# Router scores with the router weights stationary: the high and low parts side by side as one operand of 72 columns

## The chip, the cores and the metric

The kernel runs on one core of one Trainium2 chip. The metric is the time of one execution on the device in microseconds (us); of several executions the median is given. The kernel is written engine by engine: TensorE (PE in the profile, with its weight loads as PEld), VectorE (DVE), ScalarE (ACT), GpSimd (POOL) and SyncE (SP), each with its own list of instructions, tied together by semaphores.

## The reference, cut to what matters

The reference is one layer of a streaming encoder over 1024 rows of 1024 channels. The part that matters here is how a row chooses its experts:

```python
h = h + y                                     # y: the two merged branches times w_merge_out
x = rms_norm(h, norm2_g)                      # 1024 rows of 1024 channels
g_logits = x @ w_rg + b_rg                    # 4 groups
e_logits = x @ w_re + b_re                    # 32 experts
# top 1 of 4 groups, then top 2 of the 8 experts in that group, with softmax weights
# the 2048 (row, expert) pairs are sorted by expert; each expert's SwiGLU runs on its rows
```

So each row needs 36 scores: a product of 1024 rows x 1024 channels with 1024 x 36 weights, in nearly full float32 precision, since the choice of an expert hangs on it.

## The kernel before, in words

The program is a row of stages with a barrier of all engines between them: first norm, convolution branch, q/k/v, attention, merge, `residual`, `route` (the choice of experts), `experts`. The change is in `residual` alone.

Precise products are made from float32r operands, a float32 format that TensorE takes at its fast rate. Each operand is split into a high part (a rounded copy, made by ScalarE) and a low part (the difference, made by VectorE), and three matmuls are added up in PSUM. `split3` (lines 86 to 90) is that: low weights by high rows, high weights by low rows, high by high. A matmul has a stationary operand, which is loaded into the array as weights, and a moving operand that streams past it; the profile writes `out<-moving,stationary`, then the stationary operand's shape (rows*columns) and the output's (stationary columns x moving columns). Whichever operand is the stationary one, its columns become the partitions of the output.

`residual` takes the rows in 8 blocks of 128 (t = 0 to 7). For a block:

- `product(t)` on TensorE: 48 matmuls with 512 moving columns, the merge output (`rs_y` in the profile).
- `front(t)` on VectorE and ScalarE: x2 = product + x (line 1275), sum of squares (1244), root (1246), reciprocal (1278), the normed rows `rs_xn` (1283).
- `route(t)` on TensorE: 8 transposes (line 1320), so that channels lie on partitions (`rs_T`).
- `back(t)`: ScalarE makes the high part `rs_thi` of the transposed rows (1253), VectorE the low part `rs_tlo` (1290); once the scores are there VectorE adds the bias and stores them as `logits` (1292).
- `score(t)` on TensorE: 24 matmuls, 8 chunks of channels by the three products of `split3`. The rows are the stationary operand (128 columns), the router weights move (36 columns). The output `rs_l` has the rows on partitions.

TensorE's order is written by hand: product(t), score(t-2), route(t-1) for t = 1 to 7; then score(6), route(7), score(7). VectorE's order is front(t), back(t-1), and back(7) at the end. Since VectorE takes its list in order, it stands in back(t-2) until score(t-2) is through, and only then does front(t). At the end of the loop nothing is left between the steps: front(7), `rs_tlo` of block 6, score(6), route(7), `rs_thi` and `rs_tlo` of block 7, score(7), `logits` of block 7, the barrier, and then `route`, whose first steps take all eight blocks of `logits`.

Of the kernel before, what the change touches and what calls it, by code (L numbers as in the profile page):

```python
# [26 lines left out]
F32R = mybir.dt.float32r  # L27
BF16 = mybir.dt.bfloat16
I32 = mybir.dt.int32
ALU = mybir.AluOpType  # L30
ACT = mybir.ActivationFunctionType
AX = mybir.AxisListType

P = 128
BANK = 512
D = 1024
KT = D // P
SEQ = 1024
NB = SEQ // P
# [34 lines left out]
def f32(ap):  # L74

    return ap.bitcast(F32)
# [9 lines left out]
def split3(eng, out, w_hi, w_lo, x_hi, x_lo, start, stop):  # L86

    eng.matmul(out, w_lo, x_hi, start=start, stop=False)  # L88
    eng.matmul(out, w_hi, x_lo, start=False, stop=False)  # L89
    return eng.matmul(out, w_hi, x_hi, start=False, stop=stop)  # L90
# [1076 lines left out]
def residual(nc, mem, sem, ctx, io, mT, x2, logits, retired, first_raw, acc_stored):  # L1167
# [3 lines left out]
    NR = NG + NE  # L1171
# [10 lines left out]
    wr = mem.at("rs_wr", base, [P, KT, NR])  # L1182
    wr_hi = mem.at("rs_wrhi", base + 1152, [P, KT, NR], F32R)
    wr_lo = mem.at("rs_wrlo", base + 2304, [P, KT, NR], F32R)
    br = mem.at("rs_br", base + 3456, [P, NR])
    stat = mem.at("rs_stat", base + 3648, [P, 8])
    ident = io["ident"]
    py = [ctx.enter_context(nc.psum_tensor(f"rs_y{i}", [P, D], F32)) for i in range(2)]
    pT = ctx.enter_context(nc.psum_tensor("rs_T", [P, KT, P], F32))
    pl = ctx.enter_context(nc.psum_tensor("rs_l", [P, BANK], F32))  # L1190
    names = ("consts_in", "whi", "wlo", "y_done", "x2_done", "squared", "rms", "recip", "xn_done",
             "turned", "t_hi", "t_lo", "logits_mm", "logits_done", "xn_stored", "wr_hi", "wr_lo")
    (consts_in, whi, wlo, y_done, x2_done, squared, rms, recip, xn_done,
     turned, thi_done, tlo_done, logits_mm, logits_done, xn_stored, wrhi_done, wrlo_done) = (
        sem("rs_" + n) for n in names)
# [4 lines left out]
    with nc.Block() as block:  # L1200
# [22 lines left out]
        @block.gpsimd  # L1223
        def _(pool):
            for s in retired:
                pool.sem_clear(s)
            for t in range(NB):
                pool.wait_ge(xn_done, t + 1)
                pool.dma_start(io["xn"][t * P:(t + 1) * P, :], xn[t % 2][:]).then_inc(xn_stored, 16)
                pool.wait_ge(xn_stored, 16 * t + 16)  # L1230

        @block.scalar
        def _(act):
# [5 lines left out]
            act.wait_ge(consts_in, 80)  # L1239
            act.activation(wr_hi[:], wr[:], ACT.Copy).then_inc(wrhi_done, 1)  # L1240

# [20 lines left out]
        def _(dve):  # L1262
# [4 lines left out]
            dve.wait_ge(wrhi_done, 1)  # L1267
            dve.tensor_tensor(wr_lo[:], wr[:], f32(wr_hi[:]), ALU.subtract).then_inc(wrlo_done, 1)

# [18 lines left out]
            def back(t):  # L1288
                dve.wait_ge(thi_done, t + 1)
                dve.tensor_tensor(t_lo[:], pT[:], f32(t_hi[:]), ALU.subtract).then_inc(tlo_done, 1)  # L1290
                dve.wait_ge(logits_mm, t + 1)
                dve.tensor_tensor(logits[:, t, :], pl[:, 0:NR], br[:], ALU.add).then_inc(logits_done, 1)

# [7 lines left out]
        def _(pe):  # L1301
# [20 lines left out]

            def score(t):
                pe.wait_ge(tlo_done, t + 1)
                if t:
                    pe.wait_ge(logits_done, t)
                else:
                    pe.wait_ge(wrlo_done, 1)
                for k in range(KT):
                    last = split3(pe, pl[:, 0:NR], t_hi[:, k, :], t_lo[:, k, :], wr_hi[:, k, :], wr_lo[:, k, :],  # L1330
                                  k == 0, k == KT - 1)
                last.then_inc(logits_mm, 1)

            product(0)
            for t in range(1, NB):
                product(t)
                if t >= 2:
                    score(t - 2)
                route(t - 1)
            score(NB - 2)  # L1340
            route(NB - 1)
            score(NB - 1)


# [637 lines left out]
```

## Time and profile before

| | us |
|---|---|
| median of 3 runs | 2182.15 (2181.16 to 2183.52) |
| the profiled execution | 2174.88 |
| its span, first to last instruction | 2173.3 |
| TensorE busy | 2001.0 (92%) |
| VectorE busy | 1079.1 (50%) |
| ScalarE busy | 887.0 (41%) |
| GpSimd busy | 210.9 (10%) |

The profiled execution is one execution of the same program; it lies 7.27 us under the median of the runs. The residual stage runs from about 1361 us to 1506 us of the span, the choice of experts from there to about 1560 us, the experts to the end. In the page's picture of the span in 40 slices TensorE is at 9 nearly throughout; the one place where it falls to 1 is the choice of experts. `PEclk` is the granted clock of TensorE in tenths of its full speed; it falls to 5 in that place too. Start times of matmuls in a timeline tell how closely they follow each other; their lengths overlap, since matmuls are pipelined.

### The profile page before, as it was taken

Reading aid. Unit: us, or ns where it says so; the run is one execution under the profiler, and the core shown is the slowest. Engines: PE = TensorE matmul, PEld = TensorE weight load, DVE = VectorE, ACT = ScalarE, POOL = GpSimd, SP = SyncE. Lnnn points to the kernel's source line nnn. Section 1 sums busy time; section 2 is a strip of 40 time slices with the busy share of each in tenths; the row PEclk is TensorE's granted clock in tenths of the full one; section 3 lists DMA queues with packets and bytes.
Section 4 is the critical chain, followed back from the end, with each engine's and each line's share of the span. In section 5 each row is a group of like instructions: output and inputs, shape, how many; then the busy total and the mean of one; then the engine's idle time right before and its main releaser. Section 6 shows DMA issues by size and latency. Waiting matters only on the chain. (4 is left out here: it accounts for less than half of the span.)

```text
span 2173.3 us, 26780 instructions
## 1 busy us (share of the span) xinstructions
PE 2001.0 (92%) x9580; PEld 1621.8 (75%) x9580; DVE 1079.1 (50%) x1158; ACT 887.0 (41%) x1013; POOL 210.9 (10%) x231
## 2 busy tenths in 40 slices
PE   3999999999989999999999989896199999999995
PEld 3999997888868877766666667685088878888874
DVE  4322322111124442056666544333388888888883
ACT  5111112222123333234444421211187778777773
POOL 0000000000000000000000000000322232222231
PEclk9999999999999999999999999896599999999998
DMA  5643334534316645123323133431499999999995
GB/s 127 60 48 51 45 48 59 84 69 87 73 53 155 155 118 147 30 67 83 90 61 90 50 107 125 148 117 59 121 388 382 379 386 383 376 381 382 379 388 193
DMA packets 131999, 355.72 MB, mean 164 GB/s; under 512 B 16801, under 2 KB 75218, under 8 KB 107298
## 3 DMA queue, kind: packets, MB, share of 16 engines
q1 hardware_dynamic: 114530, 301.47, 45.5%
q0 software_dynamic: 17408, 53.44, 9.2%
q8 instruction: 38, 0.62, 0.1%
q14 instruction: 23, 0.19, 0.0%
HBM read 305.78 MB, written 53.29 MB: 165 GB/s over the span
## 5 line engine op out<-in xcount | busy, mean ns | idle before, releaser
L1767 DVE TENSOR_TENSOR ex_wlo<-ex_raw,ex_whi 128x2048 fp32r<-128x2048 f32 x192 | 433.1, 2285 | 89.2 <-ACT ex_whi L1703 88.4
L1703 ACT ACTIVATE ex_whi<-ex_raw 128x2048 fp32r<-128x2048 f32 x190 | 362.0, 1915 | 116.2 <-DMA ex_raw<-in_w_exp_gate_dram 54.2
L323 PE MATMUL cm_o<-h_hi,cm_wlo 128*128 128x342 f32 (+1 forms) x768 | 202.8, 359 | 4.2 <-DVE c_lo L503 4.2
L323 PE MATMUL cm_o<-h_lo,cm_whi 128*128 128x342 f32 (+1 forms) x768 | 201.4, 357 | 0.0
L323 PE MATMUL cm_o<-h_hi,cm_whi 128*128 128x342 f32 (+1 forms) x768 | 200.6, 356 | 0.0
L1064 PE MATMUL at_o<-at_pt,vx 128*128 128x512 f32 (+4 forms) x448 | 179.6, 482 | 0.0
L899 ACT ACTIVATE at_pt<-at_st 128x512 f32<-128x512 f32 (+4 forms) x224 | 101.0, 451 | 187.2 <-PE at_st L1050 146.3
L786 PE MATMUL qk_mm<-qk_wlo,h_hi 128*128 128x512 f32 (+1 forms) x416 | 167.6, 403 | 9.0 <-DVE qk_wlo L669 9.0
L313 DVE TENSOR_TENSOR cm_wlo<-cm_raw,cm_whi 128x1024 fp32r<-128x1024 f32 x48 | 58.6, 1222 | 217.3 <-ACT cm_whi L309 216.2
L787 PE MATMUL qk_mm<-qk_whi,h_lo 128*128 128x512 f32 (+1 forms) x416 | 165.5, 398 | 0.0
L788 PE MATMUL qk_mm<-qk_whi,h_hi 128*128 128x512 f32 (+1 forms) x416 | 164.2, 395 | 0.0
L323 PEld LDWEIGHTS cm_o<-h_hi,cm_wlo 128*128 128x128 f32 x768 | 136.7, 189 | 20.8 <-issue 4.6
L323 PEld LDWEIGHTS cm_o<-h_hi,cm_whi 128*128 128x128 f32 x768 | 137.0, 189 | 17.1
L323 PEld LDWEIGHTS cm_o<-h_lo,cm_whi 128*128 128x128 f32 x768 | 136.5, 189 | 17.7
L941 DVE TENSOR_REDUCE at_top<-at_s 128x1 f32<-128x352 f32 (+6 forms) x224 | 106.4, 506 | 85.0 <-PE at_s L1029 63.6
L1044 PE MATMUL at_st<-at_qa,at_ka 128*128 128x512 f32 (+4 forms) x224 | 109.3, 488 | 1.3 <-DVE at_qb L962 1.3
L88 PE MATMUL ex_pgate<-ex_whi,ex_xlo 128*128 128x512 f32 x256 | 104.8, 409 | 3.7 <-DVE ex_xlo L1772 3.6
L1025 PE MATMUL at_s<-at_ka,at_qa 128*128 128x352 f32 (+6 forms) x224 | 101.9, 455 | 2.5 <-DVE at_top L941 1.2
L88 PE MATMUL ex_pup<-ex_whi,ex_xlo 128*128 128x512 f32 x256 | 102.7, 401 | 0.0
L88 PE MATMUL ex_py<-ex_whi,ex_hlo 128*128 128x512 f32 x256 | 99.9, 390 | 2.3 <-ACT ex_y L1723 1.9
L90 PE MATMUL ex_pgate<-ex_whi,ex_xhi 128*128 128x512 f32 x256 | 101.3, 396 | 0.0
L89 PE MATMUL ex_pgate<-ex_wlo,ex_xhi 128*128 128x512 f32 x256 | 100.9, 394 | 0.0
(276 smaller groups left out, 3657.3 us busy)
## 6 DMA issues: line engine op xcount, KB each, us to landing
ex_raw<-in_w_exp_gate_dram SPq DMA_DIRECT2D x64, 1024.0 KB, 21.4
ex_raw<-in_w_exp_up_dram SPq DMA_DIRECT2D x64, 1024.0 KB, 21.3
ex_raw<-in_w_exp_down_dram SPq DMA_DIRECT2D x64, 1024.0 KB, 20.9
cm_raw<-in_w_in_dram SPq DMA_DIRECT2D x40, 512.0 KB, 8.5
qk_raw<-in_w_in_dram SPq DMA_DIRECT2D x12, 1024.0 KB, 7.8
at_ka<-ka_scratch SPq DMA_DIRECT2D x32, 260.0 KB
qa_scratch<-qk_t POOLq DMA_DIRECT2D x8, 1024.0 KB, 13.6
at_qa<-qa_scratch SPq DMA_DIRECT2D x16, 512.0 KB
```

The source lines that it names most:

```text
L88: eng.matmul(out, w_lo, x_hi, start=start, stop=False)
L90: return eng.matmul(out, w_hi, x_hi, start=False, stop=stop)
L323: last = pe.matmul(out, w[s][:, k, :], y[:, k, c], start=(k == 0 and step == 0), stop=(k == KT - 1 and step == 2))
L786: pe.matmul(mm[t % 3][0:r, :], x_hi, w_lo[:, k, :], start=(k == 0), stop=False)
L787: pe.matmul(mm[t % 3][0:r, :], x_lo, w_hi[:, k, :], start=False, stop=False)
L788: last = pe.matmul(mm[t % 3][0:r, :], x_hi, w_hi[:, k, :], start=False, stop=(k == KT - 1))
L941: dve.tensor_reduce(top3[:, i, q:q + 1], ps[p % 2][:, 0:width], AX.X, ALU.max).then_inc(max_done, 1)
L1025: pe.matmul(out, qa[s][:, rows], ka[s][:, a:a + width], start=True, stop=False)
L1044: pe.matmul(out[0:r, first:BANK], ka[s][:, keys], qa[s][:, queries], start=True, stop=False)
L1064: pe.matmul(po[c][:, first:BANK], vx[h // 8][0:r, j, h % 8 // 2, columns], pt_sb[idx % 4][0:r, first:BANK], start=(j == 0), stop=(j == QB ...
L1703: act.activation(w_hi[2 * unit + s][:], raw[par][2 * unit + s][:], ACT.Copy).then_inc(whi, 1)
L1767: dve.tensor_tensor(w_lo[par][2 * unit + s][:], raw[par][2 * unit + s][:], f32(high[:]), ALU.subtract).then_inc(wlo, 1)
```

## The change

The router weights become the stationary operand and the transposed rows the moving one. The high and low parts of the weights lie side by side in one tile `rs_wrboth` of 72 columns per chunk of channels. A chunk takes two matmuls in place of three: all 72 columns by the high rows (128 moving columns), which gives high by high in 36 partitions of the output and low by high in 36 others, and the 36 high columns by the low rows, added onto the first 36 partitions. So `score` has 16 matmuls.

The scores now lie with the experts on partitions, in two parts. VectorE copies the 72 x 128 block out of PSUM (`rs_bypart`), and one matmul more, `add_parts`, has this copy as its stationary operand and a 72 x 36 matrix of zeros and ones as its moving one (`rs_fold`): it turns the scores back and adds the two parts. It is in plain float32, not float32r. GpSimd makes `rs_fold` at the stage's start. VectorE adds the bias to what `add_parts` leaves in another place of the same PSUM bank.

```diff
--- before.py
+++ after.py
@@ -1180,18 +1180,22 @@
     sq = mem.at("rs_sq", base + 20480, [P, D])
     base += 24576
     wr = mem.at("rs_wr", base, [P, KT, NR])
-    wr_hi = mem.at("rs_wrhi", base + 1152, [P, KT, NR], F32R)
-    wr_lo = mem.at("rs_wrlo", base + 2304, [P, KT, NR], F32R)
+    wr_both = mem.at("rs_wrboth", base + 1152, [P, KT, 2 * NR], F32R)
     br = mem.at("rs_br", base + 3456, [P, NR])
     stat = mem.at("rs_stat", base + 3648, [P, 8])
+    by_part = mem.at("rs_bypart", base + 4096, [2 * NR, P])
+    fold = mem.at("rs_fold", base + 9536, [2 * NR, NR])
+    wr_hi, wr_lo = wr_both[:, :, 0:NR], wr_both[:, :, NR:2 * NR]
     ident = io["ident"]
     py = [ctx.enter_context(nc.psum_tensor(f"rs_y{i}", [P, D], F32)) for i in range(2)]
     pT = ctx.enter_context(nc.psum_tensor("rs_T", [P, KT, P], F32))
     pl = ctx.enter_context(nc.psum_tensor("rs_l", [P, BANK], F32))
     names = ("consts_in", "whi", "wlo", "y_done", "x2_done", "squared", "rms", "recip", "xn_done",
-             "turned", "t_hi", "t_lo", "logits_mm", "logits_done", "xn_stored", "wr_hi", "wr_lo")
+             "turned", "t_hi", "t_lo", "logits_mm", "logits_done", "xn_stored", "wr_hi", "wr_lo",
+             "by_part", "folded", "fold")
     (consts_in, whi, wlo, y_done, x2_done, squared, rms, recip, xn_done,
-     turned, thi_done, tlo_done, logits_mm, logits_done, xn_stored, wrhi_done, wrlo_done) = (
+     turned, thi_done, tlo_done, logits_mm, logits_done, xn_stored, wrhi_done, wrlo_done,
+     by_part_done, folded, fold_done) = (
         sem("rs_" + n) for n in names)
     x_in = [sem(f"rs_x_in{i}") for i in range(2)]
     x_blocks = io["x"].rearrange("b (t p) d -> (b t) p d", p=P)
@@ -1222,6 +1226,11 @@
 
         @block.gpsimd
         def _(pool):
+            pool.memset(fold[:], 0.0).then_inc(fold_done, 1)
+            for part in range(2):
+                pool.wait_ge(fold_done, part + 1)
+                pool.affine_select(out=fold[:], in_=fold[:], compare_op=ALU.not_equal, fill=1.0,
+                                   base=-part * NR, pattern=[[-1, NR]], channel_multiplier=1).then_inc(fold_done, 1)
             for s in retired:
                 pool.sem_clear(s)
             for t in range(NB):
@@ -1237,7 +1246,7 @@
                     act.wait_ge(raw_in[q % 2], 16 * (q // 2) + 16)
                 act.activation(w_hi[:, k, :], raw[q % 2][:, k % 2, :], ACT.Copy).then_inc(whi, 1)
             act.wait_ge(consts_in, 80)
-            act.activation(wr_hi[:], wr[:], ACT.Copy).then_inc(wrhi_done, 1)
+            act.activation(wr_hi, wr[:], ACT.Copy).then_inc(wrhi_done, 1)
 
             def front(t):
                 act.wait_ge(x2_done, 2 * t + 2)
@@ -1265,7 +1274,7 @@
                 dve.tensor_tensor(w_lo[:, k, :], raw[k // 2 % 2][:, k % 2, :], f32(w_hi[:, k, :]),
                                   ALU.subtract).then_inc(wlo, 1)
             dve.wait_ge(wrhi_done, 1)
-            dve.tensor_tensor(wr_lo[:], wr[:], f32(wr_hi[:]), ALU.subtract).then_inc(wrlo_done, 1)
+            dve.tensor_tensor(wr_lo, wr[:], f32(wr_hi), ALU.subtract).then_inc(wrlo_done, 1)
 
             def front(t):
                 dve.wait_ge(y_done, t + 1)
@@ -1289,7 +1298,9 @@
                 dve.wait_ge(thi_done, t + 1)
                 dve.tensor_tensor(t_lo[:], pT[:], f32(t_hi[:]), ALU.subtract).then_inc(tlo_done, 1)
                 dve.wait_ge(logits_mm, t + 1)
-                dve.tensor_tensor(logits[:, t, :], pl[:, 0:NR], br[:], ALU.add).then_inc(logits_done, 1)
+                dve.tensor_copy(by_part[:], pl[0:2 * NR, 0:P]).then_inc(by_part_done, 1)
+                dve.wait_ge(folded, t + 1)
+                dve.tensor_tensor(logits[:, t, :], pl[:, P:P + NR], br[:], ALU.add).then_inc(logits_done, 1)
 
             front(0)
             for t in range(1, NB):
@@ -1321,15 +1332,26 @@
                 last.then_inc(turned, 1)
 
             def score(t):
+
                 pe.wait_ge(tlo_done, t + 1)
+                if t == 0:
+                    pe.wait_ge(wrlo_done, 1)
+                both, high = pl[0:2 * NR, 0:P], pl[0:NR, 0:P]
+                pe.matmul(both, wr_both[:, 0, :], t_hi[:, 0, :], start=True, stop=False)
+                pe.matmul(high, wr_hi[:, 0, :], t_lo[:, 0, :], start=False, stop=False)
+                for k in range(1, KT):
+                    pe.matmul(high, wr_hi[:, k, :], t_lo[:, k, :], start=False, stop=False)
+                    last = pe.matmul(both, wr_both[:, k, :], t_hi[:, k, :], start=False, stop=(k == KT - 1))
+                last.then_inc(logits_mm, 1)
+
+            def add_parts(t):
+
+                pe.wait_ge(by_part_done, t + 1)
                 if t:
                     pe.wait_ge(logits_done, t)
                 else:
-                    pe.wait_ge(wrlo_done, 1)
-                for k in range(KT):
-                    last = split3(pe, pl[:, 0:NR], t_hi[:, k, :], t_lo[:, k, :], wr_hi[:, k, :], wr_lo[:, k, :],
-                                  k == 0, k == KT - 1)
-                last.then_inc(logits_mm, 1)
+                    pe.wait_ge(fold_done, 3)
+                pe.matmul(pl[:, P:P + NR], by_part[:], fold[:], start=True, stop=True).then_inc(folded, 1)
 
             product(0)
             for t in range(1, NB):
@@ -1337,9 +1359,13 @@
                 if t >= 2:
                     score(t - 2)
                 route(t - 1)
+                if t >= 2:
+                    add_parts(t - 2)
             score(NB - 2)
             route(NB - 1)
+            add_parts(NB - 2)
             score(NB - 1)
+            add_parts(NB - 1)
 
 
 def scatter_tokens(pool, io, dest, pay, blocks, scattered):
```

The rows below are in the order of each engine's list; a row has the line of its kernel, the operation, `out<-moving,stationary`, the output's shape and, in brackets, what the instruction waits for. First TensorE at the end of the stage in the kernel before: the last two matmuls of score(6), route(7) and the start of score(7).

```order
L89 MATMUL rs_l<-rs_wrlo,rs_thi 128x36
L90 MATMUL rs_l<-rs_wrhi,rs_thi 128x36
L1320 MATMUL rs_T<-ident,rs_xn_8352 128x128 [waits rs_t_lo,rs_xn_done]
L1320 MATMUL rs_T<-ident,rs_xn_8352 128x128 x7
L88 MATMUL rs_l<-rs_wrhi,rs_tlo 128x36 [waits rs_logits_done,rs_t_lo]
L89 MATMUL rs_l<-rs_wrlo,rs_thi 128x36
L90 MATMUL rs_l<-rs_wrhi,rs_thi 128x36
```

The same place in the changed kernel: the last two matmuls of score(6), route(7), add_parts(6), the start of score(7).

```order
L1343 MATMUL rs_l<-rs_tlo,rs_wrboth 36x128
L1344 MATMUL rs_l<-rs_thi,rs_wrboth 72x128
L1331 MATMUL rs_T<-ident,rs_xn_8352 128x128 [waits rs_t_lo,rs_xn_done]
L1331 MATMUL rs_T<-ident,rs_xn_8352 128x128 x7
L1354 MATMUL rs_l<-rs_fold,rs_bypart 128x36 [waits rs_logits_done,rs_by_part]
L1340 MATMUL rs_l<-rs_thi,rs_wrboth 72x128 [waits rs_t_lo]
L1341 MATMUL rs_l<-rs_tlo,rs_wrboth 36x128
```

The matmul of add_parts(6) stands between route(7) and score(7); in the loop it stands likewise behind the transposes, ahead of the next product, and after score(7) it comes last, with nothing in between. The second place is VectorE's list from the logits of block 5 to the end of the stage, in the kernel before.

```order
L1292 TENSOR_TENSOR logits<-rs_l,rs_br 128x36 [waits rs_logits_mm]
L1275 TENSOR_TENSOR x_8347<-rs_y,x_8347 128x512 [waits rs_x_in1,rs_y_done]
L1275 TENSOR_TENSOR x_8347<-rs_y,x_8347 128x512
L1278 RECIPROCAL rs_stat<-rs_stat 128x1 [waits rs_rms]
L1283 SCALAR_TENSOR_TENSOR rs_xn_8352<-x_8347,rs_stat,rs_g 128x1024 [waits rs_xn_stored,rs_turned,rs_recip]
L1290 TENSOR_TENSOR rs_tlo<-rs_T,rs_thi 128x1024 [waits rs_t_hi]
L1292 TENSOR_TENSOR logits<-rs_l,rs_br 128x36 [waits rs_logits_mm]
L1290 TENSOR_TENSOR rs_tlo<-rs_T,rs_thi 128x1024 [waits rs_t_hi]
L1292 TENSOR_TENSOR logits<-rs_l,rs_br 128x36 [waits rs_logits_mm]
```

And in the changed kernel:

```order
L1301 COPY rs_bypart<-rs_l 72x128 [waits rs_logits_mm]
L1303 TENSOR_TENSOR logits<-rs_l,rs_br 128x36 [waits rs_folded]
L1284 TENSOR_TENSOR x_8347<-rs_y,x_8347 128x512 [waits rs_x_in1,rs_y_done]
L1284 TENSOR_TENSOR x_8347<-rs_y,x_8347 128x512
L1287 RECIPROCAL rs_stat<-rs_stat 128x1 [waits rs_rms]
L1292 SCALAR_TENSOR_TENSOR rs_xn_8352<-x_8347,rs_stat,rs_g 128x1024 [waits rs_xn_stored,rs_turned,rs_recip]
L1299 TENSOR_TENSOR rs_tlo<-rs_T,rs_thi 128x1024 [waits rs_t_hi]
L1301 COPY rs_bypart<-rs_l 72x128 [waits rs_logits_mm]
L1303 TENSOR_TENSOR logits<-rs_l,rs_br 128x36 [waits rs_folded]
L1299 TENSOR_TENSOR rs_tlo<-rs_T,rs_thi 128x1024 [waits rs_t_hi]
L1301 COPY rs_bypart<-rs_l 72x128 [waits rs_logits_mm]
L1303 TENSOR_TENSOR logits<-rs_l,rs_br 128x36 [waits rs_folded]
```

Before each `logits` there is now a copy, and the `logits` wait for the fold instead of for the scores; the rest of VectorE's order stands as it was. The lists of ScalarE and SyncE are the same in both; GpSimd has one clearing and two selects more at the stage's start, ahead of its first store.

## Rows read from the trace of the kernel before

**Rows 1.** busy time by stretch: length, busy us and instructions, clock, DMA share, GB/s
```profile
1490.00:1500.00 10.00, 7.11 (x32) 6.71 (x32) 1.94 (x4) 1.02 (x1) 0.53 (x1) 0.50 0.13 54
...
1530.00:1540.00 10.00, 0.00 (x0) 0.00 (x0) 0.26 (x3) 0.00 (x0) 6.47 (x7) 0.50 0.03 1
1580.00:1600.00 20.00, 20.00 (x99) 16.45 (x98) 18.34 (x11) 17.59 (x14) 5.49 (x5) 1.00 1.01 377
```

**Rows 2.** timeline of TensorE, one turn of the loop: start, length, instruction
```profile
1437.16 0.18 PE L88 MATMUL rs_l<-rs_wrhi,rs_tlo 128*128 128x36 f32 x1
...
1439.64 0.27 PE L90 MATMUL rs_l<-rs_wrhi,rs_thi 128*128 128x36 f32 x1
1439.76 1.09 PE L1320 MATMUL rs_T<-ident,rs_xn 128*128 128x128 f32 x8
...
1440.92 0.39 PE L89 MATMUL rs_y<-rs_wlo,m_hi 128*128 128x512 f32 x1
...
1451.37 0.39 PE L90 MATMUL rs_y<-rs_whi,m_hi 128*128 128x512 f32 x1
```

**Rows 3.** timeline of VectorE, logits of three turns; idle before in brackets
```profile
1439.95 0.20 DVE L1292 TENSOR_TENSOR logits<-rs_l,rs_br 128x36 f32<-128x36 f32 x1 [7.97 <-PE rs_l L90]
...
1454.39 0.19 DVE L1292 TENSOR_TENSOR logits<-rs_l,rs_br 128x36 f32<-128x36 f32 x1 [7.96 <-PE rs_l L90]
...
1470.41 0.20 DVE L1292 TENSOR_TENSOR logits<-rs_l,rs_br 128x36 f32<-128x36 f32 x1 [9.51 <-PE rs_l L90]
```

**Rows 4.** timeline of VectorE, the stage's end
```profile
1484.85 0.19 DVE L1292 TENSOR_TENSOR logits<-rs_l,rs_br 128x36 f32<-128x36 f32 x1 [7.96 <-PE rs_l L90]
...
1499.44 1.22 DVE L1290 TENSOR_TENSOR rs_tlo<-rs_T,rs_thi 128x1024 fp32r<-128x1024 f32 x1 [2.66 <-ACT rs_thi L1253]
1506.06 0.20 DVE L1292 TENSOR_TENSOR logits<-rs_l,rs_br 128x36 f32<-128x36 f32 x1 [5.40 <-PE rs_l L90]
```

**Rows 5.** timeline of TensorE, the stage's end
```profile
1491.24 0.40 PE L88 MATMUL rs_l<-rs_wrhi,rs_tlo 128*128 128x36 f32 x1 [5.48 <-DVE rs_tlo L1290]
...
1496.16 0.38 PE L90 MATMUL rs_l<-rs_wrhi,rs_thi 128*128 128x36 f32 x1
1496.38 1.97 PE L1320 MATMUL rs_T<-ident,rs_xn 128*128 128x128 f32 x8
```

**Rows 6.** weight loads grouped by line and shape: busy us, mean ns
```profile
L787 PEld LDWEIGHTS qk_mm<-qk_whi,h_lo 128*128 128x128 f32 x384 | 72.8, 190 | 15.0
...
L787 PEld LDWEIGHTS qk_mm<-qk_whi,h_lo 128*16 128x16 f32 x32 | 3.1, 96 | 4.1
```

**Rows 7.** timeline of TensorE, 342 moving columns
```profile
300.05 0.64 PE L323 MATMUL cm_o<-h_hi,cm_wlo 128*128 128x342 f32 x3
...
301.46 0.64 PE L323 MATMUL cm_o<-h_hi,cm_wlo 128*128 128x342 f32 x3
```

**Rows 8.** timeline of TensorE, few moving columns
```profile
1043.04 0.28 PE L1045 MATMUL at_st<-at_qb,at_kb 112*128 112x144 f32 x1
1043.15 0.23 PE L1050 MATMUL at_st<-maskT,eye 128*128 128x128 bf16 x1
...
1044.95 0.17 PE L1045 MATMUL at_st<-at_qb,at_kb 112*16 112x16 f32 x1
1045.05 0.18 PE L1050 MATMUL at_st<-maskT,eye 128*16 128x16 bf16 x1
```

**Rows 9.** timeline of TensorE, a small matmul in full float32
```profile
1050.35 0.39 PE L1064 MATMUL at_o<-at_pt,vx 16*128 16x16 f32 x2
1050.67 0.50 PE L1044 MATMUL at_st<-at_qa,at_ka 128*128 128x512 f32 x1
```

**Rows 10.** VectorE grouped by line in 1360 to 1510 us: busy us, mean ns
```profile
L1275 DVE TENSOR_TENSOR x<-rs_y,x 128x512 f32<-128x512 f32 x16 | 10.2, 682 | 9.0 <-PE rs_y L90 9.0
```

**Rows 11.** timeline of TensorE, from 128 stationary columns to 16
```profile
759.57 0.60 PE L800 MATMUL qk_T<-ident,qk_qn 128*128 128x128 f32 x4
759.93 0.48 PE L786 MATMUL qk_mm<-qk_wlo,h_hi 128*16 128x512 f32 x1
```

## The prediction

> **What bounds the kernel now.** I read the busy time by stretch first, then the timelines of TensorE and VectorE across the residual stage, then groups by shape for prices. In the loop TensorE has no gap. One turn starts with score(t-2) at 1437.16, its transposes start at 1439.76, the product's second matmul at 1440.92 and its 48th at 1451.37 [rows 2]; the logits of two turns lie 1454.39 - 1439.95 = 14.44 us apart [rows 3]. A score takes 1439.76 - 1437.16 = 2.60 us of that, so what a score loses in the loop the stage loses. VectorE's 7.97 us of idle ahead of each logits are waiting for TensorE and cost nothing [rows 3].
>
> One turn is longer: from 1454.39 to 1470.41 are 16.02 us [rows 3]. The granted clock was at its lower level, 1.2 GHz, for a moment right behind that score. This cost 16.02 - 14.44 = 1.58 us.
>
> At the end of the stage the steps stand in a chain: the logits of block 5 at 1484.85 release front(7); TensorE idles 5.48 us until score(6) at 1491.24; that takes 1496.38 - 1491.24 = 5.14 us, and behind the last `rs_tlo` (1499.44 + 1.22 = 1500.66) VectorE waits 5.40 us for score(7) [rows 4, 5]. The clock is at half speed there, 0.50 [rows 1]: 23 starts from 1491.24 to 1496.16 give 0.214 us per matmul [rows 5], against 2.48 / 23 = 0.108 in the loop [rows 2]. What starts later hangs on this chain: while experts are chosen the DMAs are nearly still (0.03 of their time, 1 GB/s), and only then the expert weights come, with DMA at 1.01 and TensorE full [rows 1]. So a gain in this stage should reach the end of the program whole.
>
> **The change part by part.** *Price of a matmul with 128 moving columns.* No row shows one with 72 or 36 stationary columns in a stream. From 1440.92 to 1451.37 are 46 steps, 0.227 us for 512 columns [rows 2]; nine steps of 342 columns take 301.46 - 300.05 = 1.41, 0.157 us each [rows 7]. The slope is 0.41 ns a column, which leaves 0.068 us at 128. The weight load beside it must be no longer: 128 columns take 190 ns, 16 take 96 [rows 6], so 0.84 ns a column, 60 ns for 72 and 30 for 36. That fits under 68. It also explains the 0.108 of before: 128 x 0.84 = 107 ns of load. Ends: 0.053 (128 x 0.41, nothing else) and 0.111 (the old matmul, rounded up, if it is a floor and not its load). I take 0.068, as both rows of the same kind lead there: a score is 16 x 0.068 = 1.09 us.
>
> The Trainium skill ("TensorE: Matmul & The Clock Gate", Back-to-back issue gap) gives about 81 ns per matmul for a sustained stream of loads and matmuls with 128 columns, more than the 68 from the rows; by it a score would be an estimated 1.30 us and the whole gain 1.0 us smaller.
>
> *The fold.* The nearest row is a small plain float32 matmul of the attention stage: it stands as two instructions with 128 stationary columns, and the next starts 1050.67 - 1050.35 = 0.32 us later [rows 9]. Below it is 2 x 0.111 = 0.22. I take 0.32, the whole step. In the loop it doesn't wait for the copy: the copy can start at 1.09 + 0.27 us after the score's start (its last matmul's length as in [rows 2]) and lasts 0.29. That is 512 columns out of PSUM at 682 ns [rows 10] and 36 at 195 (0.20 or 0.19 in [rows 3]), interpolated to 128; ends 0.20 and 0.68. By 1.7 it is there, while the eight transposes, each with a 0.107 load of 128 columns, last until 1.09 + 0.86 = 1.95. VectorE is free then, as it stands in its 7.97 us wait. If that cover went, a copy of 0.68 would stall TensorE about 0.1 us.
>
> *The loop.* Score and fold cost 1.09 + 0.32 = 1.41 in place of 2.60: 1.19 us less for each of the five scores whose successor is a product, 5 x 1.19 = 5.95 (ends 5 x 0.50 and 5 x 1.53). VectorE's wait for the fold queues front(t) behind it, and front(t) is waited for by route(t), a product later; that has the 7.97 us to spare. The clock's fall behind score(3) I count as gone, with the score less than half as long: 1.58, or nothing.
>
> *The end.* Score(5): the fold's result is there at 1.09 + 0.86 + 0.32 and some 0.2 of pipeline, 2.47 us after the score's start, against 1439.95 - 1437.16 = 2.79 now [rows 2, 3]: front(7) starts 0.3 earlier (0 to 0.4). Score(6): at half clock twice 0.068, so 16 x 0.136 = 2.18 in place of 5.14: 3.0 (1.7 if 0.214 stays, 3.4 by the column time of 0.107). Add_parts(6) lies beside ScalarE's `rs_thi` of block 7 and costs nothing; uncovered it would be 0.7. Score(7): VectorE gets the scores 0.06 + 15 x 0.136 + 0.46 + 0.04 = 2.60 after `rs_tlo` (0.38 is the length of a matmul there [rows 5], 92 columns more are 0.08). Then nothing covers: copy 0.29 and 0.05 to TensorE, fold 0.06 + 0.21 + 0.38 + 0.04 = 0.69. That is 3.63 in place of 5.40, 1.8 less (ends: 0.3 more with 0.214 a matmul, a copy of 0.68 and a fold of 1.2, that is two matmuls each with its own load and length, 0.21 + 0.38; 2.3 less with 0.107 and a copy of 0.20).
>
> GpSimd's three instructions stand at the stage's start, ahead of a store whose data come some 30 us later; the router weights are still split into as many elements, now with gaps between. Both cost nothing.
>
> Sum: 5.95 + 1.58 + 0.3 + 3.0 + 1.8 = 12.6 us, from 2174.88 to 2162.3 for an execution like the profiled one. That one lies 7.27 under the median of the runs, 2182.15; I take the gain off the median: **2169.5**. Ends of the sum: 3.9 (2.5 + 0 + 0 + 1.7 - 0.3) and 15.3 (7.65 + 1.6 + 0.4 + 3.4 + 2.3).
>
> **Rivals.** *A floor per matmul.* A 16-column matmul with 16 stationary columns, which has next to nothing to load or stream, is followed 0.10 us later by the next (1044.95, 1045.05) [rows 8]. If a matmul with its load cannot follow faster than 0.111 in a stream, a score takes 1.78 and the loop gains 5 x 0.50 = 2.5; at half clock 0.136 is above the floor. Gain 9.2, 2173.0. For it: that row. Against: those attention matmuls stand between semaphore waits, the scores do not.
>
> *Half rate for few columns.* A 144-column float32r matmul is followed after 0.11 us (1043.04, 1043.15) [rows 8], which two cycles a column would give. Then 128 columns take 0.107, at half clock 0.213: loop 2.9, clock 1.6, end 0.3 + 1.7 + 0.5; gain 7.0, 2175.2. Against it: that matmul has a load of 128 columns, which is 0.107 by itself.
>
> *Loads laid bare: slower.* If the load for another stationary width cannot run beside the matmul ahead, each of the 16 pays its load (0.045 on average) and its whole length (0.27 [rows 2] and 0.04 for 92 columns more): 0.355 us, 5.7 a score. With the fold the loop loses 3.4 x 5 = 17, the end 3 + 3.7 + 4.4; with the clock's 1.6 about 26 in all, 2208. The loop turns to a loss from (2.60 - 0.32) / 16 = 0.143 us per matmul on. For it: the widths 72 and 36 alternate. Against it: where 128 stationary columns give way to 16, the first such matmul starts 0.36 us after the first of four transposes (759.57, 759.93), 0.09 each, less than a load of 128 columns [rows 11]. The Trainium skill ("TensorEngine Tiling (Array Packing)", Key Properties) says that a change of the tiling mode drains TensorE; should 36 and 72 columns be two modes, this rival is what follows. The trace at 759.57 shows no such drain for 128 to 16.
>
> *The gain does not arrive*, as something of the later stages starts by another clock: about 2182. Against it: the still DMAs of [rows 1].
>
> **How the numbers follow.** Chances: forecast 0.62, floor 0.18, half rate 0.10, loads laid bare 0.05, no arrival 0.05. The range from the ends of the sum is 2182.15 - 15.3 = 2166.9 to 2178.3; with the runs' scatter of about 1.2 below it is 2165.5 to 2178.5. It holds the first three cases and leaves out the last two. A measurement of this kernel tells about 0.2%, 4.4 us, from no change; the first three cases gain 7 or more, but the clock's phases in other stages can eat some of it: faster 0.85, same 0.10, slower 0.05.
>
> **What would show it.** Starts of `rs_l` matmuls 0.068 apart in the loop and 0.136 at the end (0.11 and 0.136 for the floor, 0.107 and 0.213 for half rate, over 0.14 for bare loads). The two instructions of the fold 0.32 us ahead of the product's first, with no wait of TensorE for VectorE except behind score(7). Logits in the loop 13.25 us apart, every turn alike. From the last `rs_tlo` to the last logits 3.6 us. Everything from the barrier on unchanged but earlier. The prediction fails if the matmuls come out right and the time does not, or if the fold shows as a wait in the loop.

## The result and the profile after

| | before | after |
|---|---|---|
| median of the paired runs, us | 2181.65 (2179.38 to 2183.52, 4 runs) | 2164.03 (2161.83 to 2165.29, 4 runs) |
| ratio | | 0.9919 [0.9901, 0.9936] |
| the profiled execution, its span | 2174.88, 2173.3 | 2165.22, 2163.5 |
| last `logits` minus start of score(0) | 97.78 | 83.19 |

The kernel became 17.6 us faster by these few executions. Two more sets, run later, gave 2179.52 before (23 runs) against 2164.88 (6 runs), and 2179.02 (9 runs) against 2164.68 (5 runs): 14.6 and 14.3 us. 12.6 were forecast, and 2164.03 lies under the range's lower end, 2165.5.

The timelines show the gain inside the residual stage. A timeline's row is start, length, engine, line, operation, and in brackets the idle time before it with what ended it. In a row of TensorE the first shape is the stationary operand's, rows*columns, and the second the moving operand's, rows x columns, not the output's (`72*128 72x36`: 72 rows on both sides, 128 stationary columns, 36 moving ones). First TensorE over one turn of the loop in the changed kernel; the rows of before are [rows 2].

```profile
1412.23 0.22 PE L1340 MATMUL rs_l<-rs_thi,rs_wrboth 128*72 128x128 f32 x1
...
1413.16 0.23 PE L1344 MATMUL rs_l<-rs_thi,rs_wrboth 128*72 128x128 f32 x1
1413.22 1.06 PE L1331 MATMUL rs_T<-ident,rs_xn 128*128 128x128 f32 x8
1414.12 0.31 PE L1354 MATMUL rs_l<-rs_fold,rs_bypart 72*128 72x36 f32 x2
1414.27 0.47 PE L88 MATMUL rs_y<-rs_whi,m_lo 128*128 128x512 f32 x1
1414.58 0.39 PE L89 MATMUL rs_y<-rs_wlo,m_hi 128*128 128x512 f32 x1
```

Fifteen steps in 1413.16 - 1412.23 = 0.93 us are 0.062 us a matmul; the score takes 1413.22 - 1412.23 = 0.99 us in place of 2.60. The fold has no bracket: TensorE does not wait for the copy. From the transposes to the product's second matmul are 1414.58 - 1413.22 = 1.36 us, against 1440.92 - 1439.76 = 1.16 without a fold [rows 2].

VectorE in the same kernel, the logits of blocks 1, 3 and 4, with one copy; they answer to [rows 3].

```profile
1426.48 0.29 DVE L1301 COPY rs_bypart<-rs_l 72x128 f32<-72x128 f32 x1 [5.52 <-PE rs_l L1344]
1427.52 0.20 DVE L1303 TENSOR_TENSOR logits<-rs_l,rs_br 128x36 f32<-128x36 f32 x1 [0.76 <-PE rs_l L1354]
...
1453.63 0.20 DVE L1303 TENSOR_TENSOR logits<-rs_l,rs_br 128x36 f32<-128x36 f32 x1 [0.76 <-PE rs_l L1354]
1466.68 0.20 DVE L1303 TENSOR_TENSOR logits<-rs_l,rs_br 128x36 f32<-128x36 f32 x1 [0.76 <-PE rs_l L1354]
```

Two turns are 1453.63 - 1427.52 = 26.11, so 13.05 each, and the turn that took 16.02 before [rows 3] is 1466.68 - 1453.63 = 13.05 too. VectorE now waits twice a turn, 5.52 for the scores and 0.76 for the fold, where it waited 7.97 once.

The stage's end, first TensorE, then VectorE, against [rows 4, 5].

```profile
1477.49 0.22 PE L1340 MATMUL rs_l<-rs_thi,rs_wrboth 128*72 128x128 f32 x1
...
1486.12 0.38 PE L1340 MATMUL rs_l<-rs_thi,rs_wrboth 128*72 128x128 f32 x1 [6.42 <-DVE rs_tlo L1299]
...
1487.87 0.32 PE L1344 MATMUL rs_l<-rs_thi,rs_wrboth 128*72 128x128 f32 x1
1487.99 1.93 PE L1331 MATMUL rs_T<-ident,rs_xn 128*128 128x128 f32 x8
1489.71 0.48 PE L1354 MATMUL rs_l<-rs_fold,rs_bypart 72*128 72x36 f32 x2
1492.29 0.38 PE L1340 MATMUL rs_l<-rs_thi,rs_wrboth 128*72 128x128 f32 x1 [2.10 <-DVE rs_tlo L1299]
...
1494.75 0.64 PE L1354 MATMUL rs_l<-rs_fold,rs_bypart 72*128 72x36 f32 x2 [0.38 <-DVE rs_bypart L1301]
```

```profile
1479.74 0.20 DVE L1303 TENSOR_TENSOR logits<-rs_l,rs_br 128x36 f32<-128x36 f32 x1 [0.76 <-PE rs_l L1354]
...
1482.67 0.16 DVE L1287 RECIPROCAL rs_stat<-rs_stat 128x1 f32<-128x1 f32 x1 [1.54 <-ACT rs_stat L1255]
1482.87 2.06 DVE L1292 SCALAR_TENSOR_TENSOR rs_xn<-x,rs_stat,rs_g 128x1024 f32<-128x1024 f32 x1
1484.85 1.22 DVE L1299 TENSOR_TENSOR rs_tlo<-rs_T,rs_thi 128x1024 fp32r<-128x1024 f32 x1
...
1491.02 1.22 DVE L1299 TENSOR_TENSOR rs_tlo<-rs_T,rs_thi 128x1024 fp32r<-128x1024 f32 x1 [0.59 <-ACT rs_thi L1262]
1494.40 0.29 DVE L1301 COPY rs_bypart<-rs_l 72x128 f32<-72x128 f32 x1 [2.17 <-PE rs_l L1344]
1495.42 0.20 DVE L1303 TENSOR_TENSOR logits<-rs_l,rs_br 128x36 f32<-128x36 f32 x1 [0.73 <-PE rs_l L1354]
```

Score(5) starts at 1477.49, 2.25 us ahead of its logits, 2.79 before [rows 2, 3]. Score(6) is 1487.99 - 1486.12 = 1.87 us long, 5.14 before, with (1487.87 - 1486.12) / 15 = 0.117 us a matmul. The granted clock is 0.50 here, as it was before: the lower level, called half clock from here on. From the end of the last `rs_tlo` (1492.24) to the last logits are 3.18 us, 5.40 before. The idle time ahead of score(6) is still there, 6.42 us where it was 5.48; the logits of block 5 still come 6.4 us ahead of it in both. Only the work behind it shrank.

What follows the stage is as long as it was, within 1 us. The first transposes of the experts in both kernels, before and then after (durations in ns, first and last start in us):

```profile
L1832 PE MATMUL ex_pxT<-ident,ex_x x256: 270/273/475, 1567.6 to 2116.7; 128*128 128x128 f32 x128
```

```profile
L1858 PE MATMUL ex_pxT<-ident,ex_x x256: 270/272/477, 1556.7 to 2105.3; 128*128 128x128 f32 x128
```

They come 61.5 us behind the last logits before, 61.3 after. The two spans differ by only 9.8 us. Of the 14.6, 4.0 are missing because score(0) started at 1408.28 in the one execution and at 1412.23 in the other; the stage's first product already started at 1363.98 and 1368.67, behind stages that the change leaves alone. Another 0.8 are lost behind the last logits (667.2 us to the end of the span before, 668.1 after).

### The profile page after: what moved, and what is told of

Read it like the earlier page. It is cut to its first block and busy times, and to the rows that moved or that the text cites. A ratio compares the mean times of both kernels' runs of the same rounds, so it can differ in the third digit from the quotient of the medians.

```text
span 2163.5 us, 26698 instructions
## 1 busy us (share of the span) xinstructions
PE 1988.2 (92%) x9532; PEld 1608.1 (74%) x9532; DVE 1081.6 (50%) x1166; ACT 887.7 (41%) x1013; POOL 209.4 (10%) x234
```

## The experiments

**The kernel before, again.** No edit.

> The kernel before, unchanged, once more with a profile of its own. The measured gain is 17.6 us, the forecast was 12.6, and the two profiled executions differ by 14.6 us within the residual stage and by 4.8 us the other way outside it. Theory A: a usual execution of the kernel before has the granted clock fall to 1.2 GHz behind two or more of the scores in the loop, 1.6 us each, where the profiled one had a single fall. Then this profile shows two to five turns of 16.0 us instead of 14.44, and a residual stage from score(0) to the last logits of 99.4 us or more (97.8 in the first profile). Theory B: the stage is as in the first profile (97.8 within 1 us, one fall or none), and the 7 us by which that execution lay under the median of the runs sit in the stages ahead of it and behind it.

2179.0 us over 12 runs, 0.9996 [0.9985, 1.0007]. Its trace has the one long turn again, in the same place, and the clock beside it (in the first profile the granted clock was 0.63 and 0.51 in the two stretches of 2 us from 1454.4 on). Windows of this kernel: start and end, length, busy us of PE, PEld, DVE, ACT and POOL, granted clock, DMA share, GB/s.

```profile
1455.00:1457.00 2.00, 2.00 (x20) 2.00 (x19) 0.00 (x0) 0.00 (x0) 0.00 (x0) 1.00 0.00 0
1457.00:1459.00 2.00, 2.00 (x14) 1.90 (x14) 1.39 (x3) 0.11 (x1) 0.00 (x0) 0.77 0.00 0
1459.00:1461.00 2.00, 2.00 (x6) 1.52 (x6) 0.57 (x2) 1.97 (x4) 0.00 (x0) 0.50 0.69 250
1461.00:1463.00 2.00, 2.00 (x9) 1.61 (x8) 2.00 (x2) 0.27 (x1) 0.00 (x0) 0.88 0.81 274
```

The logits are 16.06 us apart there (1457.46 to 1473.52) and 14.44 in the other turns. There is one such fall in this execution, not several, and from score(0) to the last logits are 97.81 us, as in the first profile. So the 3 us by which the 17.6 of the first four pairs exceed 14.6 have no place in the stage.

**The kernel before, with 128 moving columns.** The 24 matmuls of a score move 128 columns of the router weights in place of 36; what the other columns give is not used.

```diff
...
-last = split3(pe, pl[:, 0:NR], t_hi[:, k, :], t_lo[:, k, :], wr_hi[:, k, :], wr_lo[:, k, :],
+cols = slice(k * NR, k * NR + P)
+last = split3(pe, pl[:, 0:P], t_hi[:, k, :], t_lo[:, k, :], wide_hi[:, cols], wide_lo[:, cols],
```

> The kernel before, its 24 matmuls of a score as they were, but each with 128 moving columns in place of 36 (the 92 more are the following weights; their results are not used). The load of 128 stationary columns takes 0.107 us and 128 moving columns some 0.062, so a score should still take 2.6 to 2.7 us. Theory A (the clock falls behind scores with 36 moving columns, and usual executions have several falls): no turn of 16 us, every turn 14.4 to 14.6, and 3 to 7 us less than the kernel before in the runs. Theory B (one fall at most, the rest is in other stages): within 1.6 us of the kernel before.

2177.65 us over 12 runs, 0.9987 [0.9976, 0.9997]. The same place in its trace:

```profile
1453.40:1455.40 2.00, 2.00 (x20) 2.00 (x20) 0.00 (x0) 0.00 (x0) 0.00 (x0) 1.00 0.00 0
1455.40:1457.40 2.00, 2.00 (x14) 1.78 (x13) 1.39 (x3) 0.55 (x1) 0.00 (x0) 1.00 0.00 0
1457.40:1459.40 2.00, 2.00 (x11) 1.65 (x10) 1.01 (x2) 1.81 (x4) 0.00 (x0) 1.00 0.94 301
```

All turns are 14.44 us and the clock stays at its upper level (1.00). So the fall is worth some 1.6 us of the change's gain, as the prediction had it, by the trace (16.06 - 14.44); the medians (2179.52 - 2177.65 = 1.9) agree, though their interval is wide. This is one profiled execution, against two of the kernel before that both show the fall. The score is no shorter here (1455.22 - 1452.59 = 2.63 us against 2.60) and the fall is gone all the same, so a shorter score is not needed for that. And as the same 24 matmuls took the same time as with 36 columns, the moving columns were not what spaced them.

**Three products, with the stationary and the moving operand changed over.** 36 stationary columns, 24 matmuls of 128 moving columns, and the fold of one part.

```diff
...
-both, high = pl[0:2 * NR, 0:P], pl[0:NR, 0:P]
...
+high = pl[0:NR, 0:P]
+for k in range(KT):
+    last = split3(pe, high, wr_hi[:, k, :], wr_lo[:, k, :], t_hi[:, k, :], t_lo[:, k, :], k == 0, k == KT - 1)
```

> The changed kernel without the merged operand: router weights stationary with 36 columns, 128 moving columns, 24 matmuls a score (three products a chunk), and the fold turns 36 x 128 scores back without adding parts. If a matmul costs by its 128 moving columns (0.062 us at full clock), a score takes 24 x 0.062 = 1.5 us, so 0.5 more than the changed kernel in each of five turns, and at the end, at half clock, 8 x 0.11 = 0.9 more twice: 4.3 us slower than the changed kernel, 13 faster than the one before. If it costs by its load (36 columns, 0.030, against 72, 0.060), the 24 take 24 x 0.030 to 0.045 and the time is that of the changed kernel. If instead nearly all of the gain came from the clock no longer falling, this kernel is within 2 us of the changed one too, and its scores take 1.5 us all the same.

2169.35 us, 0.9949 [0.9934, 0.9965], 4.5 us more than the changed kernel measured beside it. TensorE of this kernel, a score in the loop and the first and last matmul of score(6):

```profile
1483.60 0.22 PE L88 MATMUL rs_l<-rs_thi,rs_wrboth 128*36 128x128 f32 x1
...
1485.03 1.04 PE L1331 MATMUL rs_T<-ident,rs_xn 128*128 128x128 f32 x8
...
1492.83 0.32 PE L88 MATMUL rs_l<-rs_thi,rs_wrboth 128*36 128x128 f32 x1 [6.42 <-DVE rs_tlo L1299]
...
1495.29 0.31 PE L90 MATMUL rs_l<-rs_thi,rs_wrboth 128*36 128x128 f32 x1
```

(1485.03 - 1483.60) / 24 = 0.060 us a matmul, and (1495.29 - 1492.83) / 23 = 0.107 at half clock. The changed kernel's 0.062 and 0.117 are barely more, with 72 columns in every second load. Changing the operands over, with its fold, gives some 10 of the 14.6 us, laying the parts side by side the rest.

That rest is not the eight matmuls alone, and 4.5 came near the expected 4.3 by luck. A turn is 13.77 us against 13.05: the score is 1.43 us in place of 0.99, and the other 0.28 lie in the fold, whose stationary operand now has 36 rows in place of 72. TensorE and then its weight loads (PEld) in the loop; the load's bracket is idle time for which the profile shows no releaser:

```profile
1471.27 1.04 PE L1331 MATMUL rs_T<-ident,rs_xn 128*128 128x128 f32 x8
1472.24 0.41 PE L1352 MATMUL rs_l<-rs_fold,rs_bypart 36*128 36x36 f32 x2
...
1472.92 0.39 PE L89 MATMUL rs_y<-rs_wlo,m_hi 128*128 128x512 f32 x1
```

```profile
1472.23 0.29 PEld L1352 LDWEIGHTS rs_l<-rs_fold,rs_bypart 36*128 36x128 f32 x2 [0.17 <-issue]
```

The stretch from the transposes to the product's second matmul is 1472.92 - 1471.27 = 1.65 us, against 1.36 in the changed kernel. In return score(7) ran at the upper clock in this execution (granted 1.00 from 1499 to 1502), and in the changed kernel's first two executions it did not (0.50).

**The changed kernel, again.** No edit.

> The changed kernel, unchanged, on the same chip as the others: the gain against the kernel before in the same rounds, to which the other kernels are compared. Both theories: 2162 to 2165 us, turns of 13.05 us without a fall of the clock in the loop.

2164.88 us, 0.9929 [0.9911, 0.9948]; each turn 13.05 us.

**128 stationary columns.**

```diff
-wr_both = mem.at("rs_wrboth", base + 1152, [P, KT, 2 * NR], F32R)
+wr_both = mem.at("rs_wrboth", base + 4864, [P, KT, P], F32R)
...
+both = pl[:, 0:P]
+for k in range(KT):
+    pe.matmul(both, wr_both[:, k, :], t_lo[:, k, :], start=(k == 0), stop=False)
     last = pe.matmul(both, wr_both[:, k, :], t_hi[:, k, :], start=False, stop=(k == KT - 1))
```

> The changed kernel with the stationary operand filled up to 128 columns, and both matmuls of a chunk with all 128: still 16 matmuls of 128 moving columns, the columns from 72 on go unused, and low by low is added as well. Theory: what spaces the matmuls is the longer of load and stream, and the load of 128 columns (0.107 us by the rows of the kernel before) now sets it. Then 0.107 to 0.111 apart in the loop in place of 0.063, score 1.75 in place of 1.00, 13.80 a turn; at half clock 0.214 in place of 0.117, 1.55 more for each of the last two scores: 6 x 0.75 + 3.1 = 7.6 us over the changed kernel's 2164.5, about 2172. Rival: the spacing comes from the moving columns alone (0.060 for 128), as fewer stationary columns were not what made it short. Then 0.060 apart, 13.0 a turn, no difference to the changed kernel. Second rival: alternating widths of 72 and 36 cost something of their own, which equal widths would save: then less than 0.060 or a shorter turn.

2169.64 us (2167.54 to 2173.05), 0.9964 [0.9951, 0.9977], 7.92 under the kernel before measured beside it, so of the 14.3 to 14.6 us of the other sets some 6.5 are given back. The trace, with 1504.49 - 1413.71 = 90.78 us from score(0) to the last logits against 83.19, says 7.6, as was expected. TensorE, a score in the loop and score(6):

```profile
1482.67 0.28 PE L1344 MATMUL rs_l<-rs_thi,rs_wrboth 128*128 128x128 f32 x1
...
1484.24 0.28 PE L1344 MATMUL rs_l<-rs_thi,rs_wrboth 128*128 128x128 f32 x1
...
1491.98 0.48 PE L1343 MATMUL rs_l<-rs_tlo,rs_wrboth 128*128 128x128 f32 x1 [6.42 <-DVE rs_tlo L1301]
...
1495.45 1.93 PE L1333 MATMUL rs_T<-ident,rs_xn 128*128 128x128 f32 x8
```

(1484.24 - 1482.67) / 14 = 0.112 us a matmul, and (1495.45 - 1491.98) / 16 = 0.217 at half clock; a turn is 13.78. These are the prices of the kernel before with its 128 stationary columns [rows 2, 5]. So the number of stationary columns set the pace of the old score, and fewer of them are what the change sells. That it is their load that takes the time is the reading that fits: 0.84 ns a column [rows 6] give 0.107 us for 128.

**The fold twice.**

```diff
+pe.matmul(pl[:, P:P + NR], by_part[:], fold[:], start=True, stop=True)
 pe.matmul(pl[:, P:P + NR], by_part[:], fold[:], start=True, stop=True).then_inc(folded, 1)
```

> The changed kernel with the matmul of add_parts issued twice, so a small part of the work is done a second time. In the changed kernel the transposes of a turn start at 1413.22 and the product's second matmul at 1414.58, 1.36 us; in the kernel before the same stretch without a fold takes 1.16. Theory: the fold costs TensorE 0.2 us in the loop, and not the 0.32 of the prediction. Then a second one adds 0.2 to the stretch (1.56) and to each turn (13.05 becomes 13.25), 6 x 0.2 = 1.2 up to score(5)'s fold, and about 0.45 behind score(7) at half clock: 1.6 us over the changed kernel's 2164.5. Rival: 0.32 was right, and something else in the stretch became shorter. Then 1.68 for the stretch, 13.37 a turn, 6 x 0.32 + 0.7 = 2.6 us over. Second rival: most of what a fold costs is paid once, where the width changes, and a second one directly behind it adds under 0.1 (13.15 a turn or less).

2163.92 us, 0.9936 [0.9922, 0.9949]: 13.6 under the kernel before measured beside it, 0.7 to 1.0 less than the changed kernel's 14.3 and 14.6, which the scatter of the runs does not tell from 1.6. The trace does. TensorE and then VectorE of this kernel:

```profile
1413.75 1.06 PE L1331 MATMUL rs_T<-ident,rs_xn 128*128 128x128 f32 x8
1414.65 0.31 PE L1354 MATMUL rs_l<-rs_fold,rs_bypart 72*128 72x36 f32 x2
1414.79 0.39 PE L1355 MATMUL rs_l<-rs_fold,rs_bypart 72*128 72x36 f32 x2
...
1415.33 0.40 PE L89 MATMUL rs_y<-rs_wlo,m_hi 128*128 128x512 f32 x1
```

```profile
1415.22 0.20 DVE L1303 TENSOR_TENSOR logits<-rs_l,rs_br 128x36 f32<-128x36 f32 x1 [0.98 <-PE rs_l L1355]
...
1428.48 0.20 DVE L1303 TENSOR_TENSOR logits<-rs_l,rs_br 128x36 f32<-128x36 f32 x1 [0.98 <-PE rs_l L1355]
```

The stretch is 1415.33 - 1413.75 = 1.58 us and the turn 13.26: the second fold costs 0.21 us, as much as the first one seemed to. From score(0) to the last logits are 84.87 us, 1.68 more than in the changed kernel. The rivals of 0.32 and of under 0.1 fall.

**Another last turn.** VectorE's low part of block 6 goes ahead of the reciprocal and the normed rows of block 7, and ScalarE's high part of block 6 ahead of block 7's squares.

```diff
-            for t in range(1, NB):
+            for t in range(1, NB - 1):
                 front(t)
                 back(t - 1)
+            back(NB - 2)
+            front(NB - 1)
...
+            def low(t):
+                dve.wait_ge(thi_done, t + 1)
+                dve.tensor_tensor(t_lo[:], pT[:], f32(t_hi[:]), ALU.subtract).then_inc(tlo_done, 1)
...
+                if t == NB - 1:
+                    low(t - 1)
...
+                if t != NB - 2:
+                    low(t)
```

> The changed kernel with two steps of the last turn in another order: ScalarE makes the high part of block 6 ahead of the squares of block 7, and VectorE the low part of block 6 right behind x2 of block 7, ahead of the reciprocal and the normed rows. In the changed kernel VectorE idles 1.54 us ahead of that reciprocal, and the low part (1.22 us) stands behind the normed rows, at 1484.85; score(6) waits for it until 1486.12 and route(7) stands behind score(6), until 1487.99, though its rows are there at 1484.9. Theory: the low part fits into the idle 1.54 us, score(6) starts at about 1482.4 and is through when the normed rows are there; route(7) starts at 1484.95 in place of 1487.99, and all behind it comes 3.0 us earlier: 2161.5, if the clock is at its lower level there as before. If it is still at full at score(6) and route(7), 0.8 to 2.0 us more. Rival: VectorE or ScalarE, and not TensorE's order, set the end of this stretch; then the low part only changes places with the normed rows, these come 1.2 us later, and less than 1 us is won, or something is lost.

2158.02 us, 0.991 [0.9896, 0.9923]. VectorE, then TensorE of this kernel:

```profile
1480.29 1.21 DVE L1283 TENSOR_TENSOR rs_tlo<-rs_T,rs_thi 128x1024 fp32r<-128x1024 f32 x1
1481.92 0.16 DVE L1295 RECIPROCAL rs_stat<-rs_stat 128x1 f32<-128x1 f32 x1 [0.41 <-ACT rs_stat L1255]
1482.12 2.11 DVE L1300 SCALAR_TENSOR_TENSOR rs_xn<-x,rs_stat,rs_g 128x1024 f32<-128x1024 f32 x1
```

```profile
1481.56 0.38 PE L1348 MATMUL rs_l<-rs_thi,rs_wrboth 128*72 128x128 f32 x1 [2.61 <-DVE rs_tlo L1283]
...
1484.28 1.97 PE L1339 MATMUL rs_T<-ident,rs_xn 128*128 128x128 f32 x8 [0.65 <-DVE rs_xn L1300]
```

The low part fills the idle time ahead of the reciprocal (0.41 us left of 1.54), score(6) runs beside the normed rows, and route(7) waits for its rows and no longer for score(6). From the logits of block 5 (1478.99) to the last (1491.75) are 12.76 us; the changed kernel took 15.68. The half clock is there all the same (0.50 from score(6) on), so the lower end of what was expected came, 2.92. The median lies 19.5 us under the kernel before measured beside it, some 5 under the change's gain; what of that goes beyond 2.92, this trace does not place.

To compare it with the changed kernel, both once more side by side:

> The changed kernel a third time, on the same chip as the kernel with the other last turn, so that the two can be compared run by run. Theory: the gain of the change is the 14.6 us that the stage's steps show, so 14 to 16 us under the kernel before, and every turn of the loop 13.05. Rival: part of the gain was the chance of those executions; then 12.6 or less.

> The kernel with the other last turn again. Theory: 2.9 us under the changed kernel of the same call, as from the logits of block 5 to the last logits its trace took 12.76 us, and the changed kernel's 15.68. Rival: the gain is given back in the choice of experts, which starts earlier but ends by something else; then the same time as the changed kernel.

2164.68 us (2162.84 to 2165.84), 0.9936 [0.9922, 0.9949], and 2161.52 us (2160.41 to 2162.45), 0.992 [0.9907, 0.9934]. The changed kernel is 14.3 us under the kernel before, with every turn 13.05, as was expected. The other last turn is 3.2 us faster than it by the medians, and no run of the one reaches into those of the other. It is the fastest kernel here.

## Why the prediction missed, step by step

The direction and the mechanism held: fewer loaded columns shortened the score, and the gain reached the end of the program. Two prices in the sum failed. A matmul with 128 moving columns was put at 0.068 us and took 0.062 (at half clock 0.136 and 0.117), and the fold was put at 0.32 and took 0.21. Together they hid 2.0 us of gain. The range failed too: its floor allowed for the terms, but not for the scatter of the median that it started from. The terms, in us, each read off the rows of before and after:

| term | forecast | measured | how |
|---|---|---|---|
| five turns | 5.95 | 6.95 | 5 x (14.44 - 13.05) |
| the clock's fall | 1.58 | 1.58 | 16.02 - 14.44, gone |
| score(5) to its logits | 0.3 | 0.54 | 2.79 - (1479.74 - 1477.49) |
| score(6) | 3.0 | 3.27 | 5.14 - 1.87 |
| score(7) and the fold | 1.8 | 2.22 | 5.40 - 3.18 |
| sum | 12.6 | 14.6 | 97.78 - 83.19 |

*The price of a matmul with 128 moving columns.* This step was mis-sized: 0.068 forecast, 0.062 measured in the loop; 0.136 forecast, 0.117 at half clock. It came from a slope of 0.41 ns a column through 512 and 342 columns, and a remainder of some 16 ns carried down to 128. With 36 stationary columns the matmuls follow each other after 0.060, and at half clock after 0.107, which is the column time of the prediction's lower end (0.107) with no remainder. So the remainder of 16 ns is what was wrong, and the truth lay between the two prices that were worked out, 0.053 and 0.068. That the load would fit beside the matmul held at the upper clock. At half clock a load of 72 columns is an estimated 0.121 us (72 x 0.84 ns, twice), more than 0.107, which would account for most of the 0.117. That the 128 stationary columns made the old 0.108 held: they bring 0.112 back.

The Trainium skill ("TensorE: Matmul & The Clock Gate", Back-to-back issue gap) gives some 81 ns at 128 columns; with 72 and 36 stationary columns the trace has 62, so by that figure the miss would have been larger.

*The fold.* 0.32 was taken from a matmul whose stationary operand has 16 rows [rows 9]; with 72 rows the fold costs 0.21, the lower end that was given (0.22). The loads tell the difference. That of the 16 rows (kernel before) starts only with its matmul, at 1050.35, after idle time; that of the 72 rows (changed kernel) starts 0.10 us ahead of its own, at 1414.12, beside the transposes:

```profile
1050.35 0.29 PEld L1064 LDWEIGHTS at_o<-at_pt,vx 16*128 16x128 f32 x2 [0.35 <-issue]
```

```profile
1414.02 0.30 PEld L1354 LDWEIGHTS rs_l<-rs_fold,rs_bypart 72*128 72x128 f32 x2
```

The next matmul follows 0.32 us after the one with 16 rows and 0.15 (1414.27 - 1414.12) after the fold; with the 36 rows of the three-product kernel it was 0.34 (1472.58 - 1472.24). So the step that failed here is the choice of the row: it had a load laid bare in it, which the fold of 72 rows does not pay. With the matmuls this is 13.25 - 13.05 = 0.2 us a turn, 1.0 of the missing 2.0. That TensorE waits for the copy only behind score(7) held: 0.38 us there, none in the loop.

*The clock.* The fall behind score(3) went, and the kernel with 128 moving columns shows what it was worth apart from the shorter score. The size was right, but the reason given, a score less than half as long, is not borne out: with 128 moving columns the fall was gone from a score of 2.63 us. That 1.58 came out whole is in part luck.

*The end.* Score(7)'s scores reach VectorE 2.17 us after `rs_tlo` in place of 2.60; the copy is 0.29 as forecast. The fold with its release took 0.73 against 0.69.

*The range.* Its lower end was the largest sum of the terms, 15.3, and 1.2 us of scatter. The terms gave 14.6, within those ends. Of the 5.5 us between the forecast, 2169.5, and the measured 2164.03, 2.0 are the two prices. Another 2.6 are the starting point: 2182.15 was the median of 3 executions, and the 23 run later reach from 2175.8 to 2186.1 with a median of 2179.52. The last 0.9 are the changed kernel's own scatter (2164.88 by its six later runs). With the right terms the forecast would have been 2167.5, inside the range; started from 2179.52, the range would have reached down to 2163.0 and held the result. So a range around one median should allow for that median's scatter on both sides.

*The rivals.* A floor of 0.111 and half rate (0.107) both asked for more than 0.10 a matmul and fall with 0.062. Loads laid bare asked for 0.355; widths of 72 and 36 alternate at 0.062, equal widths of 36 go at 0.060. The Trainium skill ("TensorEngine Tiling (Array Packing)", Key Properties) has a change of the tiling mode drain TensorE; no such drain shows at this change of widths, at 0.062 a matmul. What does show is a load that waits where the stationary operand has few rows, the 36 and the 16 above; whether that is such a drain, no run here tells. That the gain would not arrive falls with the experts, which start 61.3 us behind the last logits and started 61.5 behind them before.

What stays open is why the clock falls behind score(3) and not behind the other scores, why with 128 moving columns it stayed up, and why a load of few rows waits; no run here was made for that.

## What to carry to other kernels

When a stream of matmuls has few columns on one side, look which operand is loaded: 128 loaded columns cost 0.11 us a matmul whether 36 or 128 columns move, and with the small operand loaded the same product goes at 0.06 (at the upper clock). Price a small matmul from a row with as many stationary rows as it will have: here 72 rows cost 0.2 us and 36 rows 0.5 (1.65 - 1.16). Price a fold or a turn back by whether it lies beside other work; this one cost 0.2 us in the loop and 1 us (0.29 copy, 0.73 for the fold) where nothing covered it. At the end of a loop, where no next turn covers the steps, ask of each engine's list which instruction could stand in an idle gap further up: moving one low part gave 3 us more.

## What the runs showed of the hardware

- A score of 24 matmuls with 36 moving columns was followed, once in each of two executions, by a fall of the clock to its lower level (0.77 and 0.50 in the windows); in the one execution with 128 moving columns and scores as long it was not (1.00), though TensorE is busy 2.00 of 2 us in each window of both.
- Where that clock comes back after a wait differs from execution to execution: in the third run of the changed kernel the last part of the stage, from the logits of block 5 to the last, took 14.96 us (1477.59 to 1492.55) and 15.68 in the first two. Its clock was 1.00 from 1488 to 1490; in the first execution it was 0.50 from 1486 to 1496.
- A matmul in plain float32 with 36 moving columns, which stands as two instructions, costs 0.21 us between float32r matmuls if its stationary operand is 72 rows by 128 columns, and 0.49 (1.65 - 1.16) with 36 rows, where its load starts only with it.
